# Expert stage of a three-block network: head 0 scored inside the query layer's second block, 8 v rows ahead of head 1, rings of 9 and 14, five of the last v rows on VectorE

**Profiler page.** The page is one execution under the profiler, slowest core; times in us unless marked ns, Lnnn a source line. Parts: engine busy times, 40 slices in busy tenths (PEclk is TensorE's granted clock), DMA queues, the critical chain, the costliest instruction groups (busy, mean ns, idle before and its releaser), DMA issues.

```text
span 2632.8 us, 37731 instructions
## 1 busy us (share of the span) xinstructions
PE 2264.4 (86%) x13552; PEld 1833.1 (70%) x13552; DVE 1596.0 (61%) x2965; ACT 967.8 (37%) x1763; POOL 754.9 (29%) x732
## 2 busy tenths in 40 slices
PE   7998888999899898789997899895787787777878
PEld 7998767999899794579986899882673232232323
DVE  4545347654864665677457664566676666676652
ACT  4444253444444334334445453533432112121210
POOL 0000008100810460063000000000037777777774
PEclk9999998999899895689998999995799999999999
DMA  5555635555565460146543356540169999999997
GB/s 178 173 167 180 160 94 177 193 172 172 165 203 171 144 228 1 40 146 204 170 136 113 121 184 190 175 138 17 64 219 407 409 409 408 405 406 398 408 401 293
DMA packets 157152, 555.39 MB, mean 211 GB/s; under 512 B 17440, under 2 KB 22088, under 8 KB 156264
## 3 DMA queue, kind: packets, MB, share of 16 engines
q0 software_dynamic: 80640, 293.64, 28.9%
q1 hardware_dynamic: 70480, 244.87, 28.6%
q10 hardware_dynamic: 5912, 15.33, 2.4%
HBM read 548.93 MB, written 4.84 MB: 210 GB/s over the span
## 4 chain that ended last, share of the span: by engine, by line
PE 61%; DVE 14%; DMA 12%; POOL 6%; issue 4%; ACT 2%; ACTq 0%; DVEq 0%; POOLq 0%
PE psum L420 16%; PE psum L422 16%; PE psum L421 16%; PE psum L1615 6%; DMA space<-in_peer_u,idxs 5%; DMA raw<-in_na_qkv 3%; POOL raw L2221 2%; PE psum L478 2%; POOL space L2212 2%; DMA dab<-in_peer_u,idxs 2%; DVE sq L1210 1%; DVE wl L378 1%; DVE xl L1102 1%; DVE psum L1091 1%; DMA raw<-in_peer_v,idxs 1%
## 5 line engine op out<-in xcount | busy, mean ns | idle before, releaser
L378 DVE TENSOR_TENSOR wl<-raw,wh 128x1024 fp32r<-128x1024 f32 (+1 forms) x475 | 609.6, 1288 | 604.6 <-ACT wh L372 602.8
L420 PE MATMUL psum<-xh,wh 128*128 128x272 f32 (+1 forms) x2760 | 818.2, 296 | 104.4 <-DVE xl L1102 86.4
L422 PE MATMUL psum<-xh,wl 128*128 128x272 f32 (+1 forms) x2760 | 808.8, 293 | 0.0
L421 PE MATMUL psum<-xl,wh 128*128 128x272 f32 (+1 forms) x2760 | 807.5, 293 | 0.0
L372 ACT ACTIVATE wh<-raw 128x1024 fp32r<-128x1024 f32 (+1 forms) x475 | 491.0, 1037 | 528.1 <-PE psum L422 458.4
L420 PEld LDWEIGHTS psum<-xh,wh 128*128 128x128 f32 x2760 | 538.2, 195 | 118.1 <-issue 87.3
L421 PEld LDWEIGHTS psum<-xl,wh 128*128 128x128 f32 x2760 | 539.4, 195 | 0.0
L422 PEld LDWEIGHTS psum<-xh,wl 128*128 128x128 f32 x2760 | 538.9, 195 | 0.0
L1615 PE MATMUL psum<-raw,space 128*128 128x512 f32 x688 | 344.5, 639 | 102.9 <-ACT space L1452 52.8
L2212 POOL DMA_INDIRECT space<-in_peer_u,idxs x160 | 153.6, 960 | 775.3 <-DVE idxs L2014 726.2
L1615 PEld LDWEIGHTS psum<-raw,space 128*128 128x128 f32 x688 | 130.0, 201 | 315.0 <-issue 188.4
(11 more groups left out here) (277 smaller groups left out, 2261.8 us busy)
## 6 DMA issues: line engine op xcount, KB each, us to landing
raw<-in_gu SPq DMA_DIRECT2D x176, 512.0 KB, 4.0
raw<-in_dn SPq DMA_DIRECT2D x96, 512.0 KB, 4.2
space<-in_ada POOLq DMA_DIRECT2D x48, 512.0 KB, 4.8
raw<-in_up SPq DMA_DIRECT2D x32, 512.0 KB, 3.7
raw<-in_in SPq DMA_DIRECT2D x30, 512.0 KB, 3.7
raw<-in_dn SPq DMA_DIRECT2D x32, 384.0 KB, 3.2
raw<-in_na_qkv SPq DMA_DIRECT2D x24, 512.0 KB, 15.0
raw<-in_da_qkv SPq DMA_DIRECT2D x24, 512.0 KB, 4.7
```

The lines of the kernel that those rows point to most:

```text
L378: v.tensor_tensor(wl[:, n % SLOTS, 0:width], raw[:, n % SLOTS, 0:width], wh[:, n % SLOTS, 0:width].bitcast(F32), ALU.subtract).then_inc(sp ...
L420: pe.matmul(dst, wh[:, s, w_], xh_, start=first, stop=False)
L421: pe.matmul(dst, wh[:, s, w_], xl_, start=False, stop=False)
L422: mm = pe.matmul(dst, wl[:, s, w_], xh_, start=False, stop=last)
```

**Timings so far.**

| what | value |
|---|---|
| time, median of 3 runs | 2639.7 us (2635.54 to 2641.02) |
| the profiled execution's own time | 2634.51 us |
| its span | 2632.8 us |
| span, 1900 to 1920 us: PE busy, DMA share | 17.88 us of 20, 0.24 |
| 1940 to 1960 us | 19.32 us of 20, 0.97 |
| 1960 to 1980 us | 5.53 us of 20, 0.77 |
| 2100 to 2200 us | 80.51 us of 100, 1.03 (DVE busy 68.27, POOL 72.05) |
| 2600 to 2610 us | 10.00 us of 10, 0.82 |
| one dot on VectorE, L1920 | 1.220 us |
| one split on VectorE, L378 | 1.288 us on average |

**Task.**

```python
def peer_ffn(h, wq, keys, u_tab, v_tab):
    bsz, s, d = h.shape

    def chunk(ht):                       # 128 tokens
        t = ht.shape[0]
        q = (ht @ wq).reshape(t, PEER_HEADS, 2, PEER_DK)
        sa = jnp.einsum('thd,hnd->thn', q[:, :, 0], keys[0]).astype(jnp.float32)
        sb = jnp.einsum('thd,hnd->thn', q[:, :, 1], keys[1]).astype(jnp.float32)
        va, ia = lax.top_k(sa, PEER_TOPK)
        vb, ib = lax.top_k(sb, PEER_TOPK)
        cand = (va[..., :, None] + vb[..., None, :]).reshape(t, PEER_HEADS, PEER_TOPK * PEER_TOPK)
        cidx = (ia[..., :, None] * PEER_NKEYS + ib[..., None, :]).reshape(t, PEER_HEADS, PEER_TOPK * PEER_TOPK)
        top, pos = lax.top_k(cand, PEER_TOPK)
        eidx = jnp.take_along_axis(cidx, pos, axis=-1)
        g = jax.nn.softmax(top, axis=-1).astype(ht.dtype)
        u = u_tab[eidx]
        v = v_tab[eidx]
        a = jax.nn.gelu(jnp.einsum('thkd,td->thk', u, ht))
        return jnp.einsum('thk,thkd->td', g * a, v)
    ...
# at the end of the third block
    x = x + g2[:, None] * peer_ffn(h2, peer_wq[l], peer_keys[l], peer_u[l], peer_v[l])
```

**Change tried.** Head 0's scores are made inside block 1 of the query layer, between its two column tiles, and every later head's one block earlier as well. VectorE's share of the work beside that layer is placed anew, partly ahead of a block's last split. The v ring grows to 14 buffers (the freed `wh` and `wl` are 8 of them), the u ring to 9. GpSimd issues 8 v rows behind head 0's 16 u rows, ahead of head 1's first, and lets the u rows catch up by 8 later. In the last head VectorE multiplies and adds rows 2, 5, 8, 11 and 14 itself, and the copy, the turn, the update and the store of each half of the tokens go by halves of the width.

```diff
-U_RING = 8
-V_RING = 6
+U_RING = 9
+V_RING = 14
+V_LEAD = 8
+TAIL = (2, 5, 8, 11, 14)
...
+    last = len(units) - SLOTS
+    vrow = ([raw[:, (last + s) % SLOTS, :] for s in range(SLOTS)]
+            + [freed[:, a, (last + s) % SLOTS, :] for s in range(SLOTS) for a in range(2)]
+            + [flat[:, s * D:(s + 1) * D] for s in range(1, 3)])
...
 # SyncE
-            sp.wait_ge(out_ready, i + 1)
-            sp.dma_start(out[:, :, i * P:(i + 1) * P].rearrange("c p t -> p c t"), h[:, :, span(i)]).then_inc(stored, 16)
-        sp.wait_ge(stored, 32)
+            for a in range(2):
+                sp.wait_ge(out_ready, 2 * i + a + 1)
+                sp.dma_start(out[4 * a:4 * a + 4, :, i * P:(i + 1) * P].rearrange("c p t -> p c t"),
+                             h[:, 4 * a:4 * a + 4, span(i)]).then_inc(stored, 16)
+        sp.wait_ge(stored, 64)
...
 # ScalarE
         def wq3(b, i, nb):
+            if b:
+                scores_out(b - 1)
...
 # TensorE
+        def inside(b, m):
+
+            if b and m:
+                if b == 1:
+                    pe.wait_ge(keys_in, 16)
                 if b >= 3:
                     pe.wait_ge(scores_copied, b - 2)
                 pe.wait_ge(evac_done, x.e0 + 2 * b)
                 scores(b - 1)
...
+        product(pe, x, xn(SEQ), pe_xn(pe), after_block=after_block, inside=inside)
...
+                if n == HEADS - 1 and k in TAIL:
+                    continue
                 v_row(n, k)
...
 # VectorE
+        def tail_row(k):
+
+            g = (HEADS - 1) * TOPK + k
+            ga = topf[:, (HEADS - 1) % 2, 7, 0, k:k + 1]
+            v.wait_ge(v_in[g % V_RING], 16 * (g // V_RING + 1))
+            if k == TAIL[0]:
+                v.wait_ge(ga_ready, HEADS)
+                did(v.tensor_scalar(tail_rows, vrow[g % V_RING], ga, None, ALU.mult))
+            else:
+                settle(v)
+                did(v.scalar_tensor_tensor(out=tail_rows, in0=vrow[g % V_RING], scalar=ga, in1=tail_rows, op0=ALU.mult,
+                                           op1=ALU.add))
...
+            for b in range(2):
+                cs = slice(b * 512, (b + 1) * 512)
+                if i and TAIL:
+                    ins = v.tensor_tensor(token_rows[:, cs], bank[4 * i + b][:], tail_rows[:, cs], ALU.add)
+                else:
+                    ins = v.tensor_copy(token_rows[:, cs], bank[4 * i + b][:])
+                ins.then_inc(tok_copied, 1)
...
         def beside_wq3(b, i, nb):
-            if b == 2:
+            if b == 1:
                 top(0)
+            elif b == 2:
                 v.wait_ge(tok_turned, 1)
+                for k in range(3):
+                    dot(0, k)
+            elif b == 3:
+                dot(0, 5)
+                dot(0, 6)
             elif b == 4:
...
+                dot(0, 9)
+                dot(0, 10)
             elif b == 5:
...
+                dot(0, 13)
+                dot(0, 14)
+
+        def after_wq3(b, i, nb):
+
+            if b in (2, 3, 4):
+                dot(0, 4 * b - 5)
+                dot(0, 4 * b - 4)
+            elif b == 5:
+                dot(0, 15)
+                top(1)
+        walk(v, L["wq3"], dve_split, beside_wq3, after_wq3)
...
 # GpSimd, fetch_v
+            if g < SLOTS:
+                pool.wait_ge(split_done, last + g + 1)
+            elif g < 3 * SLOTS:
+                pool.wait_ge(unit_done, last + (g - SLOTS) // 2 + 1)
+            elif g < V_RING:
+                pool.wait_ge(scores_copied, PH)
+            else:
                 pool.wait_ge(acc_done, 1 + g - V_RING + 1)
...
+        for _ in range(TOPK):
+            next_u()
+        for _ in range(V_LEAD):
+            fetch_v(*vs.pop(0))
+        behind = TOPK - V_LEAD
+        while vs:
+            if us:
+                next_u()
+            fetch_v(*vs.pop(0))
+            if behind < TOPK and len(us) < 12 * TOPK and len(us) % 8 == 4:
+                next_u()
+                behind += 1
```

More of the change, by code:

```diff
@@ L143, in program @@
     h = sb("h", [P, DC, T1])
-    xh = sb("xh", [P, DC, T1], F32R)
-    xl = sb("xl", [P, DC, T1], F32R)
+    (xh, xl), (xspare,) = tenants([("xh", [P, DC, T1], F32R), ("xl", [P, DC, T1], F32R)],
+                                  [("xspare", [P, 2, DC * T1], F32)])
     sq = sb("sq", [P, DC, T1])
@@ L152, in program @@
     raw = sb("raw", [P, SLOTS, SLOT])
-    wh = sb("wh", [P, SLOTS, SLOT], F32R)
-    wl = sb("wl", [P, SLOTS, SLOT], F32R)
+    (wh, wl), (freed,) = tenants([("wh", [P, SLOTS, SLOT], F32R), ("wl", [P, SLOTS, SLOT], F32R)],
+                                 [("freed", [P, 2, SLOTS, SLOT], F32)])
     vt = sb("vt", [P, 3, D])
@@ L429, in xn, with product @@
         return lambda k: (xh[:, k, 0:width], xl[:, k, 0:width])
-    def product(pe, x, rhs, before_k=None, taken=None, taken0=None, after_block=None):
+    def product(pe, x, rhs, before_k=None, taken=None, taken0=None, after_block=None, inside=None):
         taken = evac_done if taken is None else taken
@@ L445, in before_tile @@
                             pe.wait_ge(taken, taken0 + n)
+                        if inside is not None:
+                            inside(b0 + b, m)
                     product_block(pe, x, b, b0, nb, i if turns > 1 else None, rhs,
@@ L1224, in program @@
     urow = ([space[:, s * D:(s + 1) * D] for s in range(4, 8)] + [late[:, s * D:(s + 1) * D] for s in range(3)]
-            + [space[:, 14 * D + 512:15 * D + 512]])
-    vrow = [raw[:, s, :] for s in range(SLOTS)] + [flat[:, s * D:(s + 1) * D] for s in range(1, 3)]
+            + [space[:, 14 * D + 512:15 * D + 512], flat[:, 0:D]])
+    last = len(units) - SLOTS
+    vrow = ([raw[:, (last + s) % SLOTS, :] for s in range(SLOTS)]
+            + [freed[:, a, (last + s) % SLOTS, :] for s in range(SLOTS) for a in range(2)]
+            + [flat[:, s * D:(s + 1) * D] for s in range(1, 3)])
+    token_rows = xspare[:, 0, 0:D]
+    tail_rows = xspare[:, 1, 0:D]
     keys = flat[:, D:3 * D]
@@ L1427, in scores_out @@
                      bank[4 + hd % 2][:].rearrange("p (a k) -> p a k", k=256)).then_inc(scores_copied, 1)
[L1429 to L1432, removed]
+        walk(act, x, act_split, wq3)
         scores_out(PH - 1)
@@ L1589, in after_block @@
             if b == 1:
-                pe.wait_ge(keys_in, 16)
-            if b >= 1:
+                h2_turned(0)
+        def inside(b, m):
+            if b and m:
+                if b == 1:
+                    pe.wait_ge(keys_in, 16)
                 if b >= 3:
@@ L1595, in after_block @@
                 scores(b - 1)
-            if b == 1:
-                h2_turned(0)
-        product(pe, x, xn(SEQ), pe_xn(pe), after_block=after_block)
+        product(pe, x, xn(SEQ), pe_xn(pe), after_block=after_block, inside=inside)
         seq_pe["xn"] += DC
-        after_block(PH)
+        inside(PH, 1)
         def cleared(i):
@@ L1620, in turned_back @@
         def turned_back(i):
[L1622 to L1625, removed]
+            for a in range(2):
+                pe.wait_ge(tok_copied, 2 * i + a + 1)
+                for c in range(4 * a, 4 * a + 4):
+                    mm = pe.transpose(bank[2 + a][:, (c % 4) * P:(c % 4 + 1) * P], token_rows[:, c * P:(c + 1) * P],
+                                      ident[:])
+                mm.then_inc(tok_turned, 1)
         pe.wait_ge(scores_copied, PH)
@@ L2036, in tile_copied @@
         def tile_copied(i):
-            v.wait_ge(acc_done, 1 + (i + 1) * PH * TOPK)
+            v.wait_ge(acc_done, 1 + (i + 1) * PH * TOPK - (len(TAIL) if i else 0))
+            if i and TAIL:
+                settle(v)
             for b in range(2):
-                ins = v.tensor_copy(vt[:, 0, b * 512:(b + 1) * 512], bank[4 * i + b][:])
-            ins.then_inc(tok_copied, 1)
-        def tile_out(i):
[L2045 to L2050, removed]
+                cs = slice(b * 512, (b + 1) * 512)
+                if i and TAIL:
+                    ins = v.tensor_tensor(token_rows[:, cs], bank[4 * i + b][:], tail_rows[:, cs], ALU.add)
+                else:
+                    ins = v.tensor_copy(token_rows[:, cs], bank[4 * i + b][:])
+                ins.then_inc(tok_copied, 1)
@@ L2052, in _ @@
+        def tile_out(i):
+            for a in range(2):
+                v.wait_ge(tok_turned, 3 + 2 * i + a)
+                for c in range(4 * a, 4 * a + 4):
+                    ins = v.scalar_tensor_tensor(
+                        out=h[:, c, span(i)], in0=bank[2 + a][:, (c % 4) * P:(c % 4 + 1) * P],
+                        scalar=mod[:, 40 + c:41 + c], in1=h[:, c, span(i)], op0=ALU.mult, op1=ALU.add)
+                ins.then_inc(out_ready, 1)
         v.memset(zeros, 0.0).then_inc(zeroed, 1)
@@ L2064, in beside_wq3 @@
             elif b == 5:
[L2065 to L2087, removed]
@@ L2088, in _ @@
-        walk(v, L["wq3"], dve_split, None, beside_wq3)
-        for k in range(11, TOPK):
-            dot(0, k)
+                dot(0, 13)
```

(15 more changed lines are left out.)

**Forecast.** The prediction took the expert stage's steady stream of gathered rows as bound by full DMA engines, with time to be had only ahead and behind. 2639.7 - 7 - 9 - 1.4 = 2622 us, range 2611 to 2632.

**Effect.** The kernel needs nearly the same time, 0.42% less.

The changed kernel takes 2634.55 us (median of 19 runs, 2616.93 to 2642.04); the kernel before, run beside it 19 times, 2645.06 us (2634.37 to 2656.33). The ratio is 0.9958 with a 95% interval of 0.9939 to 0.9978, that is about 11 us less, in an interval of 6 to 16 us. The forecast of 2622 us and its range of 2611 to 2632 both missed.

A forecast was written before the change was run, and what follows sets the result against it.

The forecast's parts named there:

- start of the last dot: Ahead of the steady gather stream: 8 v rows already under way, less a 3 us later restart, save 7 us.
- from there to PE's last v row: Behind the last u issue: PE's last v row ends about 31.3 us after it instead of 40.3, 9 us less.
- from there to the end: Kernel end: splitting copy, transposes and store into halves shortens the last 8.1 us by about 1.4 us.
- The forecast's 31.3 us: Behind the last u issue: 16 v rows need 20.6 us plus landing and one matmul pair, ending with PE's path.
- The 8 v rows ahead of head 1: Between heads 0 and 1: 8 rows at 1.286 us already on their way, stream restarting 3 us later, 7 us saved.
- Early scoring: Query layer's second block: head 0's selection starts about 10 us earlier, at about 1916.5; head 1's indices come at about 1970.
- Dots ahead of the splits starve PE for a few microseconds: Query layer: dots placed ahead of splits starve PE for a few microseconds, which PE makes up later.
- The feared outcome: Query layer: waiting dots delay splits, v rows and head 1's indices until about 1994; 17 us lost, 2646; no separate chance.
- Longer rings bring nothing by themselves: Steady stream: DMA engines are full while PE and VectorE have slack, so longer rings alone bring nothing.
- Five rows on VectorE: Last head: PE keeps 11 rows, 19 us after the gates; with v rows no longer held by the ring, 9 us saved.
- run 17: Not a run label: behind the last u issue PE processes 17 v rows in 29.46 us before the change, 1.73 each.
- The end in halves: After PE's last v row: copy, transposes and store in halves shorten the 8.1 us there by about 1.4.

**Why the prediction missed, though most of its terms held.**

The main cause of the gain is measured: from the clearing of the zero tile, just ahead of the query layer, to the end, the kernel takes 725.1 to 725.9 us in three profiles before the change and 709.4 to 709.7 us in four after it, 16.0 us less. Two things make it: the 8 v rows issued ahead of head 1 (the lead), without which this stretch is 10.8 us longer, and the five rows of the last head on VectorE, without which it is 8.4 us longer. Against them stands a later restart of the stream: without the lead the last dot would come 3.9 us later than in the kernel before. Scoring head 0 earlier brought 1 us at most. The forecast for the stretch was 17.4 us. Its parts, counted from the clearing:

| part | forecast | measured |
|---|---|---|
| start of the last dot (forecast for the last u issue) | 7 us earlier | 6.9 (686.7 to 679.8) |
| from there to PE's last v row | 9 us shorter | 7.2 (30.75 to 23.5) |
| from there to the end | 1.4 us shorter | 1.85 (8.15 to 6.3) |

The forecast put its boundary at the issue of the last u row, and there its two terms do not hold one by one: that issue came 12.4 us earlier, not 7, and from it to PE's last v row it took 38.6 us, not 31.3 (40.3 before). Their sum is 14.1 us against 16. The forecast's 31.3 us leave the last row about 9 us from issue to landing, close to the kernel before (a median of 8.5); the last one took about 14.5 (2616.77 to about 2631.3). With longer rings a row goes out earlier and stands in the queue for longer. Counted from the last dot, which starts when the last u row has landed, this shift drops out.

- **The 8 v rows ahead of head 1: right.** The forecast was 8 rows of 1.286 us, 10.3 us, less 3 us by which the steady stream starts again later. Head 1's indices came 3.0 us later (61.9 us after the clearing, not 58.9), and its first u row was issued 2.4 us later (62.2, not 59.7). With the lead taken away alone the stretch was 720.35 us, 10.8 more than the 709.5 with it, and the last dot started at 690.6 us, 3.9 later than in the kernel before: without the lead the head of the stage is a loss.
- **Early scoring: right that head 0's selection starts about 10 us earlier and head 1's indices come later all the same.** Head 0's indices came 9.6 us earlier. VectorE then sat idle for 5.83 us until the first u row had landed, and 15 of the 16 dots, 1.22 us each, stood ahead of the last split. With scoring and dots put back as before and the lead kept, the stretch was 710.7 us, 1.2 more than with the change, and head 1's first u row was issued at 62.5 instead of 62.2 us. Even this 1.2 us is not shown to come from the scoring: with the early scoring kept and only the last head's five rows put back on PE the last dot came as late (680.9 us after the clearing in both).
- **Dots ahead of the splits starve PE for a few microseconds: right.** PE waited once, for 4.1 us, for a split, and GpSimd 9.1 us in all for the splits that free the first four v buffers; the lead was out by 58.6 us after the clearing. The feared outcome, the 8 v rows and head 1's indices held up until 87 us after the clearing, stayed away.
- **Longer rings bring nothing by themselves: right.** With the lead taken away the rings are the only change to the steady stream, and from head 1's first u row to the last dot it took 627.9 us, against 626.9 before. With all 16 v rows of the last head on PE and the ring of 14, PE ended 30.8 us after the last dot's start, just as with the ring of 6.
- **Five rows on VectorE: right in kind, mis-sized.** The forecast of 9 us let 16 v rows land behind the last u row. But in both kernels 17 v rows are issued there, since one of head 14 is still to come; the forecast itself had PE run 17. From the last dot's start they take 21.5 us to land, some 1.27 us each, and the last one then takes PE 2.0 us: 23.5 us, as measured. With these five rows put back on PE and nothing else changed the stretch from the clearing was 717.9 us, 8.4 more, 7.3 of it behind the last dot. Five rows on VectorE with the ring of 6 kept were not run, so what they bring without the longer ring stays open.
- **The end in halves: right**, 1.85 us against 1.4; it was as short (6.3 us) with all rows on PE.
- **The time of the whole run: wrong, and that is what put the result outside the range.** Two steps of the sum failed: its starting time was 5.4 us too low, and it put the stages ahead of the query layer at nothing, as if they took the same time in every execution. The forecast took 17.4 us from 2639.7 us, the median of three runs. The next runs showed that the same kernel takes 2631 to 2659 us (107 runs, median 2646.2), and 19 runs beside the changed kernel had 2645.06. That is 5.4 us of the 12.5 us between 2622 and 2634.55. The terms above are 1.4 us. The remaining 5.5 us (and 0.3 of rounding) lie outside the stretch from the clearing to the end, 0.2 of them outside the span and the rest ahead of the clearing: the medians fell by 10.5 us, the expert stage by 16.0.

What lies ahead of the clearing is code that the change does not touch, and it differs from one execution to the next. The clearing came at 1929.97, 1928.91, 1915.35 and 1918.62 us in four profiles of the changed kernel, and at 1907.25, 1914.82 and 1914.62 in three of the kernel before. In the first layer's attention (340 to 480 us) the granted clock was 0.71, 0.71, 0.88 and 0.80 in the four, and 0.90, 0.85 and 0.84 in the three: the three latest clearings have the three lowest clocks, and the earliest has the highest. The Trainium skill's page "TensorE: Matmul & The Clock Gate", section "Part 1: The HAM clock gate (the "warmup" mystery)", says of the number of matmuls that run at the low clock at a kernel's start that it is "run-variable", as it depends on where in its cycle the activity monitor is. These profiles show that the same code gets different clocks from one execution to the next, here in the middle of the kernel; what sets them is not shown.

With 15 more runs of the changed kernel the ratios were 0.9946 and 0.9942, 14 to 15 us. Over all runs the means differ by 13.0 us with a standard error of 1.3. So of the 5.5 us that seemed lost ahead of the clearing (3.6 by the means of the same 19 and 19 runs) 3.0 us remain in all runs together. Whether they come with the change or are the draw of the runs stays open. From a split of VectorE at 501 to 524 us to the clearing the kernel before took 1406.7 to 1407.4 us in three profiles, the changed one 1406.4 to 1406.5 in three and 1411.3 in one, so nearly all that moves, moves ahead of it. The range of 21 us should have allowed for a kernel whose runs spread over 28 us.

**What to carry to other kernels.**

Where a stream of gathers is full from its start to the end, look at the two ends: fill the wait for the next indices with transfers whose addresses are known already (8 rows gave 10.8 us), and count what still has to land behind the last gather of the critical kind, rows of an earlier head included. Getting the first indices 9.6 us earlier gave 1.2 us at most, because the next step waited for a landing and for other work of the same engine. When the unchanged part of a kernel moves by 20 us between executions, cut the profiles at an instruction that both versions have and compare the stretches; the whole time then needs tens of runs for an effect of half a per cent.

**What the runs showed of the hardware.**

- Longer rings did not make the gathers faster, they made them wait: 8.5 us from issue to landing became 13.0 us at about the same 409 GB/s, since GpSimd issues one row in 1.245 us and the DMA engines move one in about 1.28. The rings alone do this: with them and without the 8 v rows ahead of head 1 the median of the u rows was 13.4 us. In the changed kernel the last u row went out 12.4 us earlier, but its dot, which waits for the landing, started only 6.9 us earlier. The issue time of a queued gather says little on when its data are there.
- The Trainium skill's page "DMA: Bandwidth & Descriptors", section "Anatomy of one DMA — SWDGE (gpsimd) path", has 2.0 us plus the bytes at 436 GB/s for one transfer from GpSimd. For a 512 KB row that makes an estimate of 3.2 us; the shortest u gather here took 4.1 us to land, and in the full stream, with a median of 13.0 us, most of the time is queueing.
- In the stretch from 340 to 480 us, with PE busy for 121 to 122 us in both executions, a granted clock of 0.71 instead of 0.90 went with 174 matmul records fewer. A busy share cannot show such a loss; the clock column does.
